# Starting the mLSTM heads of a hybrid decoder layer four half groups later, at a spacing of five instead of six

## Chip, cores and metric

One core of a Trainium2 chip. The metric is the device time of one launch in microseconds; three runs of the kernel before gave a median of 722.25 (720.71 to 722.97).

## What is computed

One step of one decoder layer, on 512 prompt tokens and 8 sample tokens (each with 1024 cached positions). All in float32, model width 1024.

```
xn = rmsnorm(x, ln1_w);  z = xn @ w_in            # q,k,v of MoBA (8 x 64), q,k,v of mLSTM (4 x 128), out-gate, gates
attn = moba_attention(q, k_all, v_all)            # prompt: causal; sample: own key + top-3 blocks of the paged cache
# mLSTM, per head: b = cumsum(log_sigmoid(f)); D[t,s] = b[t]-b[s]+i[s], m = running max, W = exp(D-m)
h = ((q k^T * W) v + decay q C) / max(|den|, exp(-m));  C_new, n_new, m_new are outputs
h = rmsnorm(h) * mlstm_norm_w * sigmoid(om)
x = x + concat(attn, h) @ w_out
x = x + square(relu(rmsnorm(x, ln2_w) @ w_up)) @ w_down;  y = rmsnorm(x, lnf_w)
```

Outputs are y for prompt and sample, the new keys and values, and C, n and m of all mLSTM heads, for the prompt (C 128 x 128 and n 128 for each of four heads) and for each sample.

## The kernel before

Each float32 product of the large matrices is made of three reduced products (high x high, high x low, low x high: L895 to L897, in `three`). The input projection has 28 column groups of 128, the output projection 8. Each group is worked in two halves of the tokens (256 and 264 columns), so there are 72 half groups, numbered 0 to 71 (`HALVES`); `half_gemm` does one. Half groups 0 to 55 are the input projection. The groups come in the order q, k, v of attention, then q, k, v of mLSTM head 0 (groups 12 to 14), of head 1 (15 to 17), of head 2 (18 to 20), of head 3 (21 to 23), then the four of the out-gate. A head's v is therefore whole after half group 29, 35, 41 or 47.

All other work of the first half of the kernel hangs on this numbering. `plan()` writes out by hand a list of named tasks for each half group. The programs of TensorE, VectorE, ScalarE and GpSimd each walk the same list, half group by half group: TensorE does the half group's product and then the tasks of that number; VectorE first takes the half group's result out of its PSUM bank (L2476) and then does its part of the tasks (and, for groups under 20, `weight_lo` of a later weight group, L1484); ScalarE does `split` (`weight_hi`, L1477) and then its part. Nothing is reordered at run time: each engine goes on in this order, and waits on semaphores where it must. SyncE walks a list of loads of its own (`loads()`): weight units, the cache pages of the samples (key pages first, then value pages), x again for the residual.

Results of tasks go through four PSUM banks, `scr`, given out in turn in the order of the tasks (`JOBS`, `open_job`). A task's job needs the bank of the fourth job before it to be empty. The projections rotate over three banks of `acc`.

The tasks of one mLSTM head `h`, with their place behind the start `s` of the head: `ml_m` (s, L1106: row of the running maximum; ScalarE makes the decay matrix `mA` of it, L1668, GpSimd cuts it to a triangle, L1983), `ml_k` (s+1, L1117: k times q; VectorE multiplies it into `mA`, L2253), `tokm` (s+3, L941: k and v turned to token rows), `ml_o` (s+4, L1130: `mA` times v; VectorE divides and makes the mean of squares, L2266 to L2277), `ml_n` and `ml_kw` (s+5: GpSimd's root, L1901; VectorE L2282, L2286), `ml_mc` (s+6, L1146: the new C and n; VectorE L2294, L2295; ScalarE then issues the store of C, L1679, and for the last head that of n of all heads from `nc_col`, L1681), `ml_t` (s+7, L1139; ScalarE L1674). `ml_m` of the next head stands at s+5 of this one in the list's code.

Around them, unchanged by the diff: the attention of the prompt (`att_s` L1211, `att_p`, `att_t` L1224, `att_o` L1236, in four tiles from half groups 13, 22, 30 and 37), the scores of the samples against the key pages (`score` on GpSimd L1949, `kred` on VectorE L2178), their choice of blocks in half groups 31 to 35 (`gate` L1152 and on VectorE L2301 to L2323, `mx_t` L1157, `own` L1163, `mx_b`), the products with the value pages `pv` of sample b in two halves (L1186, at half groups 36 and 37 for sample 0 up to 52 and 53 for sample 7; as a page has been used, SyncE loads the same page of the next sample over it), and the mLSTM step of the samples, `sm_c`, `sm_r`, `sm_rt`, in half groups 49 to 54: VectorE updates a state (L2203), ScalarE issues its store (L1643, 256 KB each) and copies the result row (`sm_rows`), TensorE turns it (L1082).

Of the kernel before, what the change touches and what calls it, by code (L numbers as in the profile page):

```python
# [125 lines left out]
def chunk_slot(n):  # L126

    return 8 + 11 * n // 16


def pv_slot(b):

    return 36 + 12 * b // 5
# [5 lines left out]
def plan():  # L139

    tasks = [[] for _ in range(N_HALVES)]

    def at(s, *names):
        tasks[s] += names

    for n in range(4):
        at(0, ("xn", n))
    at(1, ("rstd", 1), ("par2",), ("square", 0), ("square", 1))
    at(3, ("gates", 1), ("rstd", 0))
    at(4, ("gates", 0), ("qs_tok",))  # L150
    at(5, ("qb", 0), ("qb", 1), ("rows_f",), ("rows_sum",))
    at(6, ("rows_max",), ("rows_M",))
    at(7, ("rows_s",), ("rows_end",))
    at(9, ("gcols",))
    for t in range(4):
        at(11 + 2 * t, ("tokk", t))
        at((18, 20, 23, 32)[t], ("tokv", t))
        s = ATT[t]
        for n in range(3):
            at(s + n, ("att_s", t, n))  # L160
        for e in range(2):
            at(s + 3 + e, ("att_p", t, e))
            at(s + 5 + e, ("att_t", t, e))
    at(18, ("ks_tok",))
    at(25, ("va_s",))
    at(34, ("states", 0))
    at(46, ("states", 4))
    at(31, ("gate",))
    at(32, ("mx_t",), ("own",))
    at(33, ("mx_b",))  # L170
    at(34, ("p_sum",))
    at(35, ("zsum",))
    for b in range(4):
        at(35, ("s_put", b))
    for b in range(NS):
        for r in range(2):
            at(pv_slot(b) + r, ("pv", b, r))
        if b < 4:
            at(pv_slot(b) + 2, ("s_put", b + 4))
    at(pv_slot(3) + 1, ("pv_mask", 0))  # L180
    at(pv_slot(3) + 2, ("pv_pick", 0))
    at(pv_slot(7) + 1, ("pv_mask", 1))
    at(pv_slot(7) + 2, ("pv_pick", 1))
    at(pv_slot(7) + 3, ("pv_end",))
    for n in range(4 * NS):
        at(chunk_slot(n), ("score", *divmod(n, 4)))
        at(chunk_slot(n) + 1, ("kred", *divmod(n, 4)))
        if n % 4 == 1 and n >= 5:
            at(chunk_slot(n), ("qb", n // 4 + 1)) if n // 4 + 1 < NS else None
    for h in range(MH):  # L190
        s = 27 + 6 * h
        if h == 0:
            at(s, ("ml_m", 0))
        at(s + 1, ("ml_k", h))
        at(s + 3, ("tokm", h))
        at(s + 4, ("ml_o", h))
        at(s + 5, ("ml_n", h), ("ml_kw", h))
        if h + 1 < MH:
            at(s + 5, ("ml_m", h + 1))
        at(s + 6, ("ml_mc", h))  # L200
        at(s + 7, ("ml_t", h))
        at((51, 53, 55, 55)[h], ("om", h))
        at((52, 54, 55, 55)[h], ("om_mix", h))
    at(46, ("sm_prep",))
    at(48, ("vs_tok",))
    for b in range(NS):
        at(49 + b // 2, ("sm_c", b))
    for two in range(NS // 2):
        at(50 + two, ("sm_r", two))
        at(51 + two, ("sm_rt", two))  # L210
    at(54, ("sm_den",))
    at(55, ("sm_out",))
    at(56, ("sm_rs",), ("sm_end",))
    for s, j in ((60, 3), (61, 0), (61, 4), (62, 1), (62, 5), (63, 2), (63, 6), (64, 7)):
        if j == 0:
            at(s, ("xt_s",))
        at(s, ("xt", j))
    for j in range(KT):
        at(min(62 + j if j < LATE_X else 58 + 2 * j, N_HALVES - 1), ("x2", j))

    for t in range(4):
        at(ATT[t] + 8, ("att_o", t), ("mix_att", t))

    scratch = {
        "par2": 1, "rstd": 1, "xn": 1, "gates": 1, "gcols": 1, "qs_tok": 1, "qb": 1, "vs_tok": 1, "tokk": 1, "tokv": 1, "tokm": 2,
        "sm_prep": 2, "sm_c": 1, "sm_r": 1, "sm_rt": 1, "ml_m": 1, "ml_k": 3, "ml_o": 2, "ml_t": 1, "ml_mc": 1,
        "sm_den": 1, "sm_out": 2, "sm_rs": 1, "ks_tok": 1, "gate": 1, "mx_t": 1, "own": 1, "va_s": 1, "mx_b": 1,
        "zsum": 1, "att_s": 2, "att_t": 3, "att_o": 1, "pv_pick": 1, "pv_end": 1, "xt": 1, "xt_s": 1,
    }
    jobs = {}  # L230

    def job(*key):
        jobs[key] = len(jobs)

    job("param", 0)
    job("xs", 0)
    for n in range(4):
        job("x1", n)
    for names in tasks:
        for name in names:  # L240
            n = scratch.get(name[0], 0)
            for i in range(n):
                job(*name, i)
    for i in range(NT + 1):
        job("yt", i, 0)
    for part in range(2):
        job("ysum", part)
        for i in Y_TILES[part]:
            job("yt", i, 1)
    return tasks, jobs  # L250
# [122 lines left out]
N_DOWN = 16 * 6 + 16  # L373

TASKS, JOBS = plan()
LOADS = loads()

# [2398 lines left out]
```

How the kernel before makes its waits and increments, by code:

```python
        def open_job(pe, *key):  # L673
            n = JOBS[key]
            if n >= 4:
                pe.wait_ge(scr_free[n % 4], n // 4)
            return scr[:, n % 4, :]
# [1 line left out]
        def full(eng, *key):  # L679
            eng.wait_ge(s_scr_full, JOBS[key] + 1)
            return bank(*key)
# [4 lines left out]
        def evacuated(eng, *key):  # L686
            n = JOBS[key]
            eng.wait_ge(scr_free[n % 4], n // 4 + 1)
# [1 line left out]
        def page_used(eng, b, j):  # L690
            eng.wait_ge(s_pv_used, PAGES * b + j + 1)
# [43 lines left out]
        def lo_made(eng, n, i=0):  # L736
            if on_pool(n):
                eng.wait_ge(s_d_lo, pool_units(n + 1) + POOL_LOOP * i)
            else:
                eng.wait_ge(s_u_lo, n + 1 - pool_units(n + 1) + DVE_LOOP * i)
# [1 line left out]
        def raw_used(eng, r, i=0):  # L743
            first, n = RAW_FREE[r - 1] if r else 0, RAW_FREE[r]
            if any(on_pool(u) for u in range(first, n)):
                eng.wait_ge(s_d_lo, pool_units(n) + POOL_LOOP * i)
            if not all(on_pool(u) for u in range(first, n)):
                eng.wait_ge(s_u_lo, n - pool_units(n) + DVE_LOOP * i)
# [25 lines left out]
        @block.sync  # L775
# [4 lines left out]
            def unit(r):  # L780
                if r >= 2:
                    sp.wait_ge(s_w_lo_ok, 2 * (r - 1))
                for n in range(UNIT_PARTS[r]):
                    wide = 2 // UNIT_PARTS[r] * P
                    if r < N_IN // 2:
# [27 lines left out]
            sp.wait_ge(s_pt_in, 16)  # L814
            full(sp, "x1", 3)
            sp.wait_ge(s_x_sq_ok, 2)
            for j in range(4, PAGES):
```

## Time and profile before

| | |
|---|---|
| median of three runs | 722.25 us |
| the profiled execution | 722.32 us, of which the span on the core is 720.6 us |
| TensorE busy | 695.6 us of the span |
| VectorE, ScalarE, GpSimd busy | 450.9, 295.9, 313.9 us |
| mean granted clock of TensorE | 0.989 of full |
| moved by DMA | 100.41 MB |

The input projection ends about 302 us into the span; the output projection and the MLP fill the rest, nearly all of it TensorE. How to read the views: the windows give busy time of each engine in a stretch, the granted clock and the DMA engines' mean busy share; the waits name who was waited for; a timeline gives instructions in order, with the idle time ahead of them in brackets; the chain of waits is what ended last, followed backwards.

### The profile page before, as it was taken

The page shows a single profiled execution, that of the slowest core. Times are in us where ns is not written, and L with a number is a line of the kernel's source. Part 1 is how long each engine was busy: PE and PEld are TensorE (multiplying, and loading weights), DVE is VectorE, ACT ScalarE, POOL GpSimd, SP SyncE. Part 2 cuts the span into 40 slices and gives each one's busy share as a digit, 9 for nine tenths or more (in the row PEclk, how much of TensorE's full clock was granted, in tenths as well). Part 3 has the DMA queues.
Part 4 walks back from the last instruction along what each step waited for, and adds up shares of the span by engine and source line. Part 5 has one row for each costly group of instructions (what it writes and reads, how often), then busy time and mean ns, then how long its engine had stood idle before and what let it go on. Part 6 is the DMA issues. An engine that isn't in the chain of part 4 may idle for free.

```text
span 720.6 us, 15199 instructions
## 1 busy us (share of the span) xinstructions
PE 695.6 (97%) x5563; PEld 646.0 (90%) x5563; DVE 450.9 (63%) x894; ACT 295.9 (41%) x568; POOL 313.9 (44%) x229
## 2 busy tenths in 40 slices
PE   6989999999999999899989999999999999999996
PEld 6988788868778787699989999999999999999996
DVE  4497989875433347435688696765748567485133
ACT  6242643635352223126555534343353353444222
POOL 6227998912323144144436805325070441706531
PEclk9999899999999999999999999999999999999999
DMA  7726898834556859733301333323133131433103
GB/s 239 233 95 196 267 283 256 242 114 136 174 162 196 281 192 160 256 94 113 117 1 60 118 117 104 91 100 119 58 116 116 58 116 60 131 105 117 59 1 120
DMA packets 88633, 100.41 MB, mean 139 GB/s; under 512 B 5374, under 2 KB 64338, under 8 KB 88570
## 3 DMA queue, kind: packets, MB, share of 16 engines
q1 hardware_dynamic: 74566, 92.91, 41.2%
q10 hardware_dynamic: 14004, 6.67, 3.9%
q8 instruction: 39, 0.64, 0.4%
q14 instruction: 24, 0.20, 0.1%
HBM read 92.92 MB, written 6.64 MB: 138 GB/s over the span
## 4 chain that ended last, share of the span: by engine, by line
PE 82%; DVE 8%; ACT 3%; issue 2%; DMA 2%; POOL 1%; SPq 1%; ACTq 0%; DVEq 0%; POOLq 0%
PE acc L895 7%; PE acc L896 7%; PE acc L897 7%; PE acc L1399 5%; PE acc L1398 5%; PE acc L1400 5%; PE acc L1364 4%; PE acc L1365 4%; PE acc L1366 4%; PE scr L1399 3%; PE scr L1400 3%; PE scr L1398 3%; PE scr L1364 3%; PE scr L1365 3%; PE scr L1366 3%
## 5 line engine op out<-in xcount | busy, mean ns | idle before, releaser
L895 PE MATMUL acc<-act_hi,w_hi 128*128 128x256 f32 (+1 forms) x416 | 123.8, 298 | 1.2 <-DVE zT L2476 1.2
L896 PE MATMUL acc<-act_lo,w_hi 128*128 128x256 f32 (+1 forms) x416 | 119.1, 286 | 0.0
L897 PE MATMUL acc<-act_hi,w_lo 128*128 128x256 f32 (+1 forms) x416 | 118.7, 285 | 0.0
L1994 POOL TENSOR_TENSOR h_lo<-relu,h_hi 128x520 fp32r<-128x520 f32 x32 | 44.5, 1392 | 166.2 <-ACT h_hi L1785 165.8
L1949 POOL TENSOR_TENSOR prod<-kv,Qb 128x1024 f32<-128x1024 f32 x32 | 85.8, 2712 | 34.5 <-DVE S L2178 18.4
L1484 POOL TENSOR_TENSOR w_lo<-raw,w_hi 128x1024 fp32r<-128x1024 f32 x20 | 47.6, 2381 | 95.0 <-ACT w_hi L1477 95.0
L895 PEld LDWEIGHTS acc<-act_hi,w_hi 128*128 128x128 f32 x416 | 80.1, 193 | 8.6 <-issue 5.7
L896 PEld LDWEIGHTS acc<-act_lo,w_hi 128*128 128x128 f32 x416 | 80.3, 193 | 0.0
L897 PEld LDWEIGHTS acc<-act_hi,w_lo 128*128 128x128 f32 x416 | 80.0, 192 | 0.0
L2495 DVE TENSOR_TENSOR xT<-acc,xT 128x260 f32<-128x260 f32 x64 | 26.4, 427 | 54.9 <-PE acc L1400 54.9
L2476 DVE TENSOR_TENSOR zT<-acc,rstd 128x264 f32<-128x264 f32 (+1 forms) x56 | 23.5, 423 | 52.4 <-PE acc L897 49.7
L1398 PE MATMUL acc<-h_hi,w_hi 128*128 128x260 f32 x176 | 49.9, 283 | 0.0
L1399 PE MATMUL acc<-h_lo,w_hi 128*128 128x260 f32 x176 | 49.7, 283 | 0.0
L1400 PE MATMUL acc<-h_hi,w_lo 128*128 128x260 f32 x176 | 49.6, 282 | 0.0
L1477 ACT ACTIVATE w_hi<-raw 128x1024 fp32r<-128x1024 f32 x36 | 37.8, 1055 | 27.6 <-PE acc L897 23.2
L1773 ACT ACTIVATE w_hi<-w_sum 128x512 fp32r<-128x512 f32 x35 | 21.4, 628 | 66.0 <-DVE w_sum L2510 51.0
L2001 POOL TENSOR_TENSOR w_lo<-raw,w_hi 128x512 fp32r<-128x512 f32 x21 | 31.0, 1490 | 38.0 <-ACT w_hi L1773 38.0
L1784 ACT ACTIVATE relu<-relu 128x520 f32<-128x520 f32 x32 | 20.3, 636 | 65.4 <-DVE relu L2585 65.4
L2178 DVE TENSOR_REDUCE S<-prod 128x16 f32<-128x1024 f32 x32 | 38.3, 1211 | 7.4 <-POOL prod L1949 7.4
L1399 PE MATMUL acc<-h_lo,u_hi 128*128 128x260 f32 x144 | 40.8, 283 | 0.0
L1398 PE MATMUL acc<-h_hi,u_hi 128*128 128x260 f32 x144 | 40.7, 282 | 0.0
L1399 PE MATMUL scr<-h_lo,w_hi 128*128 128x260 f32 x144 | 40.7, 282 | 0.0
(422 smaller groups left out, 2314.6 us busy)
## 6 DMA issues: line engine op xcount, KB each, us to landing
kv<-in_cache_k_dram SPq DMA_DIRECT2D x64, 256.0 KB, 3.5
kv<-in_cache_v_dram SPq DMA_DIRECT2D x64, 256.0 KB, 3.2
raw<-in_w_up_dram SPq DMA_DIRECT2D x16, 1024.0 KB, 5.4
raw_d<-in_w_down_dram SPq DMA_DIRECT2D x12, 1024.0 KB, 5.1
raw<-in_w_in_dram SPq DMA_DIRECT2D x14, 512.0 KB, 5.7
raw<-in_w_in_dram SPq DMA_DIRECT2D x7, 1024.0 KB, 6.9
x_tok<-in_x_prompt_dram SPq DMA_DIRECT2D x8, 512.0 KB, 8.3
raw<-in_w_out_dram SPq DMA_DIRECT2D x4, 1024.0 KB, 7.4
```

The costliest lines, as they stand in the source:

```text
L895: pe.matmul(out, w_hi[:, slot, k, :], hi[k][:, cols], start=(n == 0), stop=False)
L896: pe.matmul(out, w_hi[:, slot, k, :], lo[k][:, cols], start=False, stop=False)
L897: mm = pe.matmul(out, w_lo[:, slot, k, :], hi[k][:, cols], start=False, stop=(n == KT - 1))
L1364: pe.matmul(out, u_hi[n % RING][:, k, :], hi[k], start=(k == 0), stop=False)
L1365: pe.matmul(out, u_hi[n % RING][:, k, :], lo[k], start=False, stop=False)
L1366: mm = pe.matmul(out, u_lo[n % RING][:, k, :], hi[k], start=False, stop=(k == 3))
L1398: pe.matmul(out, w[0], h_hi[:, k, cols], start=first, stop=False)
L1399: pe.matmul(out, w[0], h_lo[:, k, cols], start=False, stop=False)
L1400: mm = pe.matmul(out, w[1], h_hi[:, k, cols], start=False, stop=last)
L1484: eng.tensor_tensor(w_lo[:, slot, :, :], raw[:, r_slot, :, side * P:(side + 1) * P], w_hi[:, slot, :, :].bitcast(F32), ALU.subtract).then_ ...
L1949: pool.tensor_tensor(prod[:, n % 2, :].rearrange("p (j n) -> p j n", j=2), kv[:, 2 * c:2 * c + 2, :], Qb[:, b % 2:b % 2 + 1, :].to_broadca ...
L1994: pool.tensor_tensor(h_lo[:, t, :], relu2[:, t % 2, :], h_hi[:, t, :].bitcast(F32), ALU.subtract).then_inc(s_hs_lo, 1)
```

## The change

The start of head h is half group 31 + 5h instead of 27 + 6h, so the starts go from 27, 33, 39, 45 to 31, 36, 41, 46. All eight tasks of a head move with its start. Nothing else of the list changes; the banks of `scr` are given out in the new order.

```diff
     for h in range(MH):
-        s = 27 + 6 * h
+        s = 31 + 5 * h
         if h == 0:
             at(s, ("ml_m", 0))
         at(s + 1, ("ml_k", h))
         at(s + 3, ("tokm", h))
         at(s + 4, ("ml_o", h))
         at(s + 5, ("ml_n", h), ("ml_kw", h))
         if h + 1 < MH:
             at(s + 5, ("ml_m", h + 1))
         at(s + 6, ("ml_mc", h))
         at(s + 7, ("ml_t", h))
```

One place where the spacing shows: `ml_m` of head h + 1 keeps its place at s+5 of head h. Before, that was one half group ahead of the start of head h + 1; now it is at it.

## Rows read from the trace of the kernel before

**Rows 1.** The page, part 1: engine, busy us, share, instructions.

```profile
PE 695.6 (97%) x5563; PEld 646.0 (90%) x5563; DVE 450.9 (63%) x894; ACT 295.9 (41%) x568; POOL 313.9 (44%) x229
```

**Rows 2.** TensorE's waits, 100 to 330 us: who for whom, total us, times, longest.

```profile
PE acc L1186 <- DMA kv<-in_cache_v_dram: 1.9, 2, 1.7
PE acc L895 <- DVE mix L2243: 1.0, 1, 1.0
```

**Rows 3.** TensorE's timeline, half groups 30 to 32: start, us, line, operands, [idle before].

```profile
144.99 1.09 PE L941 MATMUL scr<-ident,zT 128*128 128x128 f32 x8
153.23 2.40 PE L1130 MATMUL scr<-vm_tok,mA 128*128 128x129 f32 x20
160.09 0.63 PE L941 MATMUL scr<-ident,zT 128*128 128x128 f32 x4 [0.55 <-DVE m_h L2270]
163.67 0.60 PE L1163 MATMUL scr<-own_prod,even 128*128 128x32 f32 x4 [2.38 <-DVE nmax L2406]
164.20 0.49 PE L1106 MATMUL scr<-M_split,both 36*128 36x512 f32 x1
```

**Rows 4.** Windows: us, then PE, PEld, DVE, ACT, POOL busy, clock, DMA share, GB/s.

```profile
165.00:170.00 5.00, 5.00 (x29) 4.79 (x28) 2.57 (x6) 2.76 (x9) 1.02 (x4) 0.66 0.55 150
```

**Rows 5.** VectorE's timeline, half groups 28 to 32.

```profile
141.06 1.68 DVE L1484 TENSOR_TENSOR w_lo<-raw,w_hi 128x1024 fp32r<-128x1024 f32 x1
153.43 0.69 DVE L2301 TENSOR_REDUCE gate<-scr 128x256 f32<-128x512 f32 x1
158.83 0.19 DVE L2323 TENSOR_TENSOR own_prod<-zT 128x32 f32<-128x32 f32 x1
158.93 0.16 DVE L2266 SCALAR_TENSOR_TENSOR m_den<-scr,g_col 128x2 f32<-128x2 f32 x1
162.42 0.17 DVE L2277 TENSOR_SCALAR m_rs<-m_ss 128x4 f32<-128x4 f32 x1
```

**Rows 6.** GpSimd's timeline: six score products in a row, 122 to 138 us.

```profile
122.25 16.05 POOL L1949 TENSOR_TENSOR prod<-kv,Qb 128x1024 f32<-128x1024 f32 x6 [0.26 <-DVE S L2178]
```

**Rows 7.** TensorE's timeline: value products of samples 3 and 4, first halves.

```profile
226.61 1.06 PE L1186 MATMUL acc<-kv,S_wide 128*32 128x512 f32 x8
237.39 1.06 PE L1186 MATMUL acc<-kv,S_wide 128*32 128x512 f32 x8
```

**Rows 8.** The page, part 6: DMA issues of the value pages: KB, median us to landing.

```profile
kv<-in_cache_v_dram SPq DMA_DIRECT2D x64, 256.0 KB, 3.2
```

**Rows 9.** TensorE's timeline: value products of samples 6 and 7, second halves.

```profile
274.23 1.06 PE L1186 MATMUL acc<-kv,S_wide 128*32 128x512 f32 x8
290.07 1.05 PE L1186 MATMUL acc<-kv,S_wide 128*32 128x512 f32 x2 [1.72 <-DMA kv<-in_cache_v_dram]
291.31 1.66 PE L1186 MATMUL acc<-kv,S_wide 128*32 128x512 f32 x2 [0.20 <-DMA kv<-in_cache_v_dram]
```

**Rows 10.** The chain of waits, 262 to 300 us: its longest piece.

```profile
280.14 11.13 DMA kv<-in_cache_v_dram
```

**Rows 11.** Windows, 285 to 295 us, columns as in Rows 4.

```profile
285.00:290.00 5.00, 3.35 (x23) 2.29 (x22) 1.87 (x8) 0.41 (x1) 0.11 (x1) 1.00 0.97 138
290.00:295.00 5.00, 4.73 (x24) 1.62 (x25) 1.37 (x3) 0.26 (x1) 0.00 (x0) 0.66 1.03 367
```

**Rows 12.** ScalarE's timeline with its DMA queue (ACTq), 277 to 295 us.

```profile
277.19 0.46 ACTq L1681 DMA_DIRECT2D out_dram<-nc_col  x1
277.68 1.13 ACTq L1643 DMA_DIRECT2D out_dram<-Cs_z  x2
285.37 6.79 ACTq L1643 DMA_DIRECT2D out_dram<-Cs_b  x2
294.74 0.38 ACT L1544 ACTIVATE sm_rows<-scr 128x256 f32<-128x256 f32 x1 [9.33 <-PE scr L1074]
```

**Rows 13.** DMA packets by size, 262 to 277 us and 277 to 280 us.

```profile
DMA packets 3513, 4.17 MB, mean 278 GB/s; under 512 B 205, under 2 KB 2253, under 8 KB 3512
DMA packets 822, 0.62 MB, mean 205 GB/s; under 512 B 388, under 2 KB 567, under 8 KB 822
```

## The prediction, made before the changed kernel was run

> **What bounds the kernel.** I read the page's busy times first: TensorE is busy 695.6 of the 720.6 us span [rows 1], so a change of order alone can only win back idle time of TensorE or time in which its clock is low. The diff moves work; it neither adds nor removes an instruction. So next I read who TensorE waits for in the stretch of the heads, and then, for each such place, the timelines of the engine named.
>
> There are two places. In half groups 31 and 32 TensorE waits 0.55 us, 0.3 us and 2.38 us for VectorE [rows 3], and the clock is then granted at 0.66 on average in the next 5 us [rows 4]: 3.4 us of them at its lower level (1.2 instead of 2.4 GHz), a loss of 1.7 us. In half group 53 it waits 1.9 us for value pages of sample 7 [rows 2, 9], and the clock again reads 0.66 [rows 11], another 1.7 us. The third wait, 1.0 us, is for the end of the sample chain (L2243). I call the first two A and B; with their clocks they hold 3.2 + 1.7 = 4.9 us and 1.9 + 1.7 = 3.6 us.
>
> **Part A, heads away from the gate of the samples.** VectorE's chain there is: the block choice of the samples from 153.43 to about 159.0 (5.5 us), then head 0's divisions and mean of squares from 158.93 to 162.59 (3.7 us), then 0.3 us of emptying `acc`, then `att_s`, after which L1163's bank is free [rows 5, 3]. The change takes the 3.7 us out of it, since `ml_o` of head 0 moves from 31 to 35. But it also takes work from TensorE ahead of the same place: `tokm` of head 0 (1.0 us), `ml_o` (2.4) and `ml_m` of head 1 (0.4) go behind half group 32 [rows 3]: 3.8 us. `ml_m` and `ml_k` of head 0 (0.4 and 2.2 us) come from 27 and 28 to 31 and 32. So TensorE comes early as well, and the question is which of the two is late.
>
> I followed both with the durations of the trace. The scores set the pace until half group 30: GpSimd does six products in a row, 2.7 us each, to 138.3 [rows 6]. Without the 1.0 us of `mA` triangles the last two end at 144.0, and VectorE's last `kred` at about 145.9. ScalarE's exponentials and its copy of the attention output, VectorE's 0.7 us for it and 1.2 us of `weight_lo`, `acc` and `att_s` bring VectorE to its gate work at 149.6 instead of 153.4. It ends at 155.1, and `att_s` of half group 32 at 156.1 and 156.7. TensorE has finished the product of half group 32 by 153.0 and `tokv` by 154.6. It then waits 0.5 us for `mx_t`, 0.9 for `own`, 0.2 for the first bank of `ml_k` and 0.5 for the second (that bank holds `tokv`, which ScalarE copies only after the exponentials). A further wait of some 0.7 us instead of 0.2 comes at `att_t` in half group 28, as VectorE's copy does not come earlier. The product of half group 33 begins at about 159.4 instead of 164.6: 5.2 us earlier, of which 3.8 are work put off. Rounded down for VectorE's `weight_lo` at half group 28, which took 1.68 us [rows 5] and may be slower beside GpSimd, the gain is 1.2 us. It is below the 3.2 us of idle time, since the 5.5 us of block choice stay where they are. The bounds: a loss of 1 us (if VectorE's part does not come earlier at all than 151.5), and a gain of 3.2. I keep the low clock after it: some 2 us of waits remain within 5 us. If it goes, that is 1.7 us more.
>
> **The middle, half groups 36 to 49.** TensorE has no wait there now, and each engine's order inside a head stays. I went through the banks of `scr` in the new order: the closest is half group 42, with `att_t`, `ml_mc`, `ml_k` in a row, where a bank comes back about 1 us ahead of its use. What gets tighter is the value pages. SyncE may overwrite a page when it has been used. Between the first halves of samples 3 and 4 there are 10.8 us [rows 7]; `ml_o` and `ml_m` leave (2.8 us) and `tokm` and `ml_t` come (1.5), so 9.5 us remain. The last of four pages was issued 5.9 us after the start of the products that free them [rows 9, 10] and a page lands in 3.2 us [rows 8]: 9.1 us, against 9.5 plus 0.75 until it is needed. I cost this at nothing; if the cover goes, it is up to 1 us there and as much at the first half of sample 6, where 12.5 us shrink to about 11.
>
> **Part B, the store of n.** With `ml_mc` of head 3, ScalarE issues the store from `nc_col`: 128 x 4 values of 4 bytes, each a run of its own. It is issued at 277.19 [rows 12], and small packets jump from 205 in 15 us to 388 in 3 us [rows 13]. From 280 to 290 us the DMA engines are busy by their records, yet move little: 138 GB/s at a share of 0.97 from 285 to 290, against 367 at 1.03 right after [rows 11]. In just this stretch a value page needs 11.13 us to land instead of 3.2 [rows 10, 8], and TensorE waits for it. All stores of sample states behind the store of n are slow as well: the last pair holds ScalarE's DMA queue for 6.79 us [rows 12].
>
> The change puts `ml_mc` of head 3 from 51 to 52. The pages of sample 7 that are late now are asked for after the second half of sample 6, which stays in 51. Measured from the start of the first half of sample 6 (half group 50), I get: `ml_o` in 50, second half at 7.8, its four pages issued from 9.6 to 13.7 and landed by 17; first half of sample 7 at 13.5, `ml_mc` at 14.5 to 15.6, the store of n issued at 16.6 to 17.6; second half of sample 7 at 20.2. So the pages are there 3 us before they are needed, and the slow stretch begins behind them. Sample stores 0 to 3 also go out ahead of it rather than 0 and 1 alone. What lies in the slow stretch then is states 4 to 7, a unit of `w_out` and x for the residual, none of them needed for 20 us. That saves 1.9 us of wait, and with no wait the clock should hold: 3.6 us. Against it, the bank for `sm_r` in half group 52 is now that of `ml_mc`, which VectorE frees late: 0.5 us. Net 3.1. Bounds: nothing (if the small stores are not the cause), and 3.6.
>
> The Trainium skill ("DMA: Bandwidth & Descriptors", Specifications) says that below 512 B the DMA engine does a read-modify-write. The trace agrees in so far as the slow stretch follows 512 runs of 4 bytes; it cannot show the mechanism. The same page (Queues, rings and completion order) says that each engine takes turns between its queues; by this the store would slow SyncE's pages wherever it falls beside them, and only its time against the pages counts, which is what I use.
>
> **Sum.** 722.3 (span and what lies around it) - 1.2 - 3.1 = 718.0 us. The profiled execution is at the median of 722.25, so nothing is to be converted. The wait of 1.0 us at L2243 stays: its chain is in half groups 54 to 56, which do not change.
>
> **Rivals.** (1) Both clocks hold: 718.0 - 1.7 = 716.3. For it: A's waits are shorter and split up. Against: VectorE is still the late one. (2) The small stores are not the cause of B, only the amount of state stores and loads, and the pages are as late as now, with 0.4 us less cover (`ml_t` leaves, `ml_mc` comes ahead): 722.3 - 1.2 = 721.1 and up to 721.5. For it: DMA share is near 1 from 265 to 275 already. Against: the rate is at its lowest when packets are fewest. (3) Slower: ScalarE's queue. The state stores of half group 53 stand ahead of the copy of `sm_rows` on ScalarE, and TensorE needs that copy in half group 54. Now the queue is free at 292.2, 15 us after the store of n, and the copy is made at 294.74 without harm [rows 12]. After, the store of n is 9 us later in the order, and TensorE wants the copy at 26 on the scale above. If the queue is held 15 us again, it comes at 32: 6 us of wait and 1.7 of clock, 718.0 + 7.7 = 725.7. It decides from 9 us of holding on, and costs 1 us for each us more. Against it: only four state stores stand behind the store of n then instead of six, so the queue should hardly fill. (4) The diff makes nothing of A or loses 1 us there and meets the short page gap: 719.2 to 721.
>
> **Chances.** Forecast 0.42 (718.0, from 716.8 to 719.5); both clocks 0.17 (716.3); the store is not the cause 0.18 (721.3); ScalarE's queue 0.11 (721 to 726, 723.5 in the middle); A or the middle worse 0.12 (720). A measurement of this kernel can tell 0.3% from no change, 2.2 us, so faster is below 720.1, slower above 724.4. Faster: 0.42 + 0.17 + half of the last = 0.66. Slower: 0.05 of the queue, and 0.03 for a page or bank I followed wrongly: 0.08. Same: 0.26. For 8 in 10 the range runs from 715.6 to 722.4; below are cases in which A's waits vanish too, above is most of the queue case.
>
> **What would show it.** A right: the block choice starts near 149.6 and TensorE's waits by half group 32 are of `mx_t`, `own` and `ml_k`, together 2 to 2.5 us. B right: no wait for value pages in half group 53, the store of n issued after the last value page, and a low rate of some 10 us behind it. Wrong: pages still landing in 11 us with the store of n behind them; a wait of `sm_rt` (L1082) for ScalarE in half group 54; a wait at L1186 in half group 45 or 50.

## The result, and the profile of the changed kernel

| | before | changed |
|---|---|---|
| median | 722.61 us (720.71 to 725.14, 4 runs) | 714.61 us (714.21 to 717.32, 4 runs) |
| ratio | | 0.9895, 95% interval 0.9874 to 0.9915 |
| the profiled execution | 722.32 us, span 720.6 | 717.32 us, span 715.6 |

The change makes the kernel 1.05% faster, 8.0 us. The forecast was 718.0 with a range down to 715.6: the sign was right, the size was not. In a later batch the same two kernels stood at 714.55 and 720.81 us (below, `again`).

The profiled execution of the changed kernel is the slowest of its four. It has waits of 1.3 and 0.8 us for VectorE's `mix` at half group 56, where the second profile (`again`, 715.08 us, span 713.4) has one of 1.0, as before [rows 2], and one more stretch of low clock later on (0.77 from 370 to 375 us). So the account below is made on the second profile, and rows of the first are shown where both agree.

The page of the changed kernel, part 1 (engine, busy us, share, instructions; it answers to [rows 1]):

```profile
PE 690.6 (97%) x5563; PEld 643.4 (90%) x5563; DVE 448.0 (63%) x894; ACT 296.1 (41%) x568; POOL 313.6 (44%) x229
```

TensorE's waits from 100 to 330 us in the changed kernel (columns as in [rows 2]):

```profile
PE acc L895 <- DVE mix L2243: 1.3, 1, 1.3
PE scr L1157 <- DVE page_max L2321: 1.0, 1, 1.0
PE scr L1163 <- DVE nmax L2406: 0.8, 1, 0.8
PE acc L895 <- DVE mix L2442: 0.8, 1, 0.8
PE scr L1224 <- DVE pT_a L2424: 0.5, 1, 0.5
PE scr L1117 <- ACT v_tok L1544: 0.2, 1, 0.2
```

The row for the value pages (L1186) is gone. At the block choice, the waits of 0.55, 0.3 and 2.38 us [rows 3] have become 1.0 (L1157), 0.8 (L1163) and 0.2 (L1117): 3.2 us in all before, 2.0 after. To see what each is worth I compare the starts of the products of half groups 26, 53 and 54, since at 54 the same work is behind TensorE in both kernels. TensorE's timeline of the kernel before (start, us, line, operands), half groups 26, 34, 53 and 54:

```profile
123.37 0.39 PE L895 MATMUL acc<-act_hi,w_hi 128*128 128x256 f32 x1
170.53 0.37 PE L895 MATMUL acc<-act_hi,w_hi 128*128 128x256 f32 x1
284.12 0.39 PE L895 MATMUL acc<-act_hi,w_hi 128*128 128x264 f32 x1
294.54 0.58 PE L895 MATMUL acc<-act_hi,w_hi 128*128 128x256 f32 x1
```

and of the changed kernel:

```profile
122.42 0.39 PE L895 MATMUL acc<-act_hi,w_hi 128*128 128x256 f32 x1
163.70 0.39 PE L895 MATMUL acc<-act_hi,w_hi 128*128 128x256 f32 x1
281.50 0.39 PE L895 MATMUL acc<-act_hi,w_hi 128*128 128x264 f32 x1
286.98 0.39 PE L895 MATMUL acc<-act_hi,w_hi 128*128 128x256 f32 x1
```

and of its second profile, half groups 26, 53 and 54:

```profile
122.84 0.39 PE L895 MATMUL acc<-act_hi,w_hi 128*128 128x256 f32 x1
281.96 0.39 PE L895 MATMUL acc<-act_hi,w_hi 128*128 128x264 f32 x1
287.43 0.39 PE L895 MATMUL acc<-act_hi,w_hi 128*128 128x256 f32 x1
```

- Up to half group 26 nothing is changed: 123.37 - 122.84 = 0.5 us are the execution's own.
- From 26 to 53: 160.75 before, 159.12 after. That is 1.6 us less, of which 0.5 is `ml_t` of head 3, which now comes behind 53. So part A and the middle together gained 1.1 us.
- From 53 to 54: 10.42 before, 5.47 after, the 0.5 of `ml_t` in it. Part B gained 5.45 us.
- Behind 54: 720.6 - 294.5 = 426.1 and 713.4 - 287.4 = 426.0 us. Nothing.

The sum is 7.1 us of the 7.2 between the two spans. The first profile has the same 286.98 - 281.50 = 5.48 us from 53 to 54, and loses 2.6 us behind it. By these profiles part A gave what was forecast (1.2), part B 5.4 us instead of 3.1. What part A is worth when the clock behaves otherwise is told below at `e2`.

The DMA engines and the clock in the changed kernel (windows, columns as in [rows 4]) at part A and part B:

```profile
155.00:160.00 5.00, 4.40 (x14) 2.80 (x15) 2.59 (x10) 2.00 (x5) 0.00 (x0) 0.76 0.18 53
285.00:290.00 5.00, 5.00 (x54) 3.91 (x46) 1.51 (x4) 2.94 (x5) 0.84 (x1) 1.00 1.21 198
290.00:295.00 5.00, 5.00 (x39) 3.96 (x38) 3.35 (x10) 0.13 (x1) 1.54 (x1) 1.00 0.97 58
```

Compare [rows 11]. The slow stretch of the DMA engines is still there, 58 GB/s at a share of 0.97; it has moved to 290 to 295 us, and TensorE is busy for all of it.

### The profile page after: what moved, and what is told of

The parts are those of the page before. It is cut to its first block, busy times and chain, and to the rows that moved or that the text cites. A ratio compares the mean times of both kernels' runs of the same rounds, so it can differ in the third digit from the quotient of the medians.

```text
span 715.6 us, 15200 instructions
## 1 busy us (share of the span) xinstructions
PE 690.6 (97%) x5563; PEld 643.4 (90%) x5563; DVE 448.0 (63%) x894; ACT 296.1 (41%) x568; POOL 313.6 (44%) x229
## 4 chain that ended last, share of the span: by engine, by line
PE 78%; DVE 10%; ACT 4%; POOL 3%; issue 3%; DMA 1%; ACTq 0%; SPq 0%; DVEq 0%; POOLq 0%
PE acc L895 6%; PE acc L896 6%; PE acc L897 6%; PE acc L1399 5%; PE acc L1398 5%; PE acc L1400 5%; PE acc L1364 4%; PE acc L1366 4%; PE acc L1365 4%; PE scr L1399 3%; PE scr L1400 3%; PE scr L1398 3%; PE scr L1364 3%; PE scr L1365 3%; PE scr L1366 3%
## 5 line engine op out<-in xcount | busy, mean ns | idle before, releaser
L896 PE MATMUL acc<-act_lo,w_hi 128*128 128x256 f32 (+1 forms) x416 | 117.6, 283 | 0.0
L1949 POOL TENSOR_TENSOR prod<-kv,Qb 128x1024 f32<-128x1024 f32 x32 | 85.9, 2717 | 33.5 <-DVE S L2178 16.6
L896 PEld LDWEIGHTS acc<-act_lo,w_hi 128*128 128x128 f32 x416 | 78.7, 189 | 0.0
L897 PEld LDWEIGHTS acc<-act_hi,w_lo 128*128 128x128 f32 x416 | 78.5, 189 | 0.0
```

The costliest lines, as they stand in the source:

```text
L896: pe.matmul(out, w_hi[:, slot, k, :], lo[k][:, cols], start=False, stop=False)
L897: mm = pe.matmul(out, w_lo[:, slot, k, :], hi[k][:, cols], start=False, stop=(n == KT - 1))
L1949: pool.tensor_tensor(prod[:, n % 2, :].rearrange("p (j n) -> p j n", j=2), kv[:, 2 * c:2 * c + 2, :], Qb[:, b % 2:b % 2 + 1, :].to_broadca ...
```

## Experiments

Each kernel differs from the one before, or from the changed one, by the diff shown. "Before" is measured in the same batch on the same chip. The theory: A is worth 1.2 us (2.9 if the clock holds) and B hangs on the place of the store of n against the value pages, not on the heads. The rival: the amount of other transfers makes the pages late, and all the gain comes from the heads' new spacing.

### again: the changed kernel once more

> The changed kernel once more, beside the others. Its profiled execution took 717.3 us, the three timed ones 714.2 to 714.6, while before stood at 722.3 in its profile and 720.7 to 725.1 timed. If the traces tell the whole of the gain (the wait for value pages and the low clock behind it gone, 3.6 us; 0.2 us at the block choice; 1.1 us given back in half group 56; the rest a start that differs from run to run), the timed gain is 3 to 5 us. If there is a second gain that the one profile hides, such as the low clock behind the block choice appearing in some executions only, it stays at 7 to 8 us.

Measured: 714.55 us (714.27 to 716.45), before 720.81 (719.66 to 723.26), ratio 0.9913 (0.9898 to 0.9927). The changed kernel is where it was; the kernel before is 1.8 us faster here. So the gain is 6.3 us in this batch and 8.0 in the first; 6.3 lies between the two outcomes that had been expected (3 to 5, or 7 to 8).

### e1_n_store_late: the kernel before, the store of n alone moved

```diff
 # ScalarE, ml_mc
     act.dma_start(C_prompt[0, 0, h, :, :], C_stage[:, h, :]).then_inc(s_out_C, 16)
-    if h == MH - 1:
-        act.dma_start(n_prompt[0, 0].rearrange("h d -> d h"), nc_col[:, :]).then_inc(s_out_C, 16)
...
     for what, e in PHASES[:3]:
         phase(what, e)
+    act.dma_start(n_prompt[0, 0].rearrange("h d -> d h"), nc_col[:, :]).then_inc(s_out_C, 16)
     with act.Fori(0, 2) as i:
```

> The kernel before with one thing moved: the store of n (128 x 4 values of 4 bytes) is issued after the third phase of the MLP instead of with ml_mc of head 3. Theory: this store is what makes the value pages of sample 7 late; without it the wait of 1.9 us at L1186 and the low clock behind it are gone, about 3.6 us less than before (718.7), less up to 1 us given back by the end of the sample chain in half group 56. Rival: the amount of state stores and page loads is what makes them late; then nothing moves (722) and pages still take some 11 us to land.

Measured: 717.69 us (717.41 to 718.95) against 720.81, ratio 0.9956 (0.9943 to 0.9969); on another chip (e1_again) 718.01 (717.4 to 718.34) against 723.61, 0.9919 (0.9891 to 0.9947).

> The kernel before with the store of n late, on the chip of this batch, to set against before on the same chip. Its gain was 3.1 us on a chip where before took 720.8, while the schedule alone (e4) gained 5.4 on one where before took 723.2. If the chip's memory sets how long the pages are held up, the gain goes with the time of before: 5 us or more where before takes 723, about 3 where it takes 721. If the two edits differ by themselves, e1 stays at 3.

No head is moved, and 3.1 and 5.6 us are gained. Windows and TensorE's timeline of e1, half groups 53 and 54:

```profile
285.00:290.00 5.00, 5.00 (x58) 3.69 (x50) 2.94 (x12) 0.91 (x2) 0.56 (x1) 1.00 0.99 315
285.07 0.39 PE L895 MATMUL acc<-act_hi,w_hi 128*128 128x264 f32 x1
290.11 0.39 PE L895 MATMUL acc<-act_hi,w_hi 128*128 128x256 f32 x1
```

The DMA engines move 315 GB/s where they moved 138 [rows 11], and from product 53 to product 54 it is 5.04 us instead of 10.42. The rival (amount of transfers) falls: all other transfers are as before. Where 3.6 us or a little less was expected, the two batches gave 3.1 and 5.6. e1 itself takes the same time in both, so the difference lies in the kernel before. That the gain goes with the time of `before` was one of the two outcomes expected; that the chip's memory is the reason is not shown.

### e2_after_n_late: the changed kernel with the same late store

The diff is that of e1, on the changed kernel.

> The changed kernel with the store of n issued after the third phase of the MLP. Theory: in the changed kernel the store already lies behind the last value page, and nobody waits for what it slows, so this is the same as the changed kernel within 1 us. Rival: the slow stretch still costs (w_out, x for the residual, state stores) and this is faster by 1 us or more.

Measured: 714.54 us (714.29 to 715.48), ratio 0.9908 (0.9895 to 0.9922) to 720.81: the same as the changed kernel (714.55). Where the change has put the store of n, nobody pays for it.

e1 and e2 were measured in one batch, neither has a hold-up of the pages, and they differ only in the places of the heads: 717.69 - 714.54 = 3.15 us. So the heads are worth more here than the 1.1 us of the account above. From product 26 to product 54 their profiles take 167.30 and 164.59 us, 2.7 apart, and 1.7 of that is clock: behind the block choice e1 spends 6.8 us at the lower level, e2 and the two profiles of the changed kernel 3.4, and so does the first profile of the kernel before.

### e3_n_store_early: the changed kernel with the store of n put back beside the pages

The values of heads 0 to 2 (384 of 512) are stored in half group 51, ahead of the state stores there, and head 3's with its `ml_mc` in 52.

```diff
 # ScalarE, sm_r
+    if two == 1:
+        act.dma_start(n_prompt[0, 0, 0:3].rearrange("h d -> d h"), nc_col[:, 0:3]).then_inc(s_out_C, 16)
     for b in (2 * two, 2 * two + 1):
...
     if h == MH - 1:
-        act.dma_start(n_prompt[0, 0].rearrange("h d -> d h"), nc_col[:, :]).then_inc(s_out_C, 16)
+        act.dma_start(n_prompt[0, 0, 3:4].rearrange("h d -> d h"), nc_col[:, 3:4]).then_inc(s_out_C, 16)
```

> The changed kernel with n of heads 0 to 2 (384 of the 512 values of 4 bytes) stored in half group 51, ahead of the state stores there, where the whole store stood in the kernel before; head 3's part goes with ml_mc in 52. The order of all other work is that of the changed kernel. Theory (the small stores slow the pages of sample 7): the wait at L1186 in half group 53 is back, 2 to 5 us slower than the changed kernel. Rival (it is the order of the heads that freed the pages): same as the changed kernel within 1 us.

Measured: 716.79 us (716.16 to 718.84), before 723.21, ratio 0.9912 (0.9894 to 0.9931). That is 2.2 us slower than the changed kernel, which was not run in this batch but stood at 714.61 and 714.55 in two others. ScalarE's queue, the chain's longest piece, TensorE's wait and a window:

```profile
268.84 0.38 ACTq L1642 DMA_DIRECT2D out_dram<-nc_col  x1
269.37 11.31 DMA kv<-in_cache_v_dram
PE acc L1186 <- DMA kv<-in_cache_v_dram: 1.0, 1, 1.0
275.00:280.00 5.00, 4.69 (x27) 2.59 (x25) 3.53 (x12) 1.27 (x2) 4.17 (x3) 1.00 0.82 90
```

The store issued at 268.84 brings back the page of over 11 us and the wait, now one half group earlier. In the profile it takes 10.11 us from product 52 to product 53, where the second profile of the changed kernel takes 6.71: 3.4 us lost, with the clock at 1.00. With the heads in their new places and the store in its old one, the hold-up follows the store. It costs less than before: the clock held, there were 384 values instead of 512, and the pages met them at another point; these three were not taken apart, and why the timed loss is below 3.4 us isn't known.

### e4_last_head_only: the kernel before, head 3 one half group later

```diff
-        s = 27 + 6 * h
+        s = (27, 33, 39, 46)[h]
...
-            at(s + 5, ("ml_m", h + 1))
+            at((27, 32, 38, 45)[h + 1], ("ml_m", h + 1))
```

> Part B by the schedule alone: heads start at 27, 33, 39 and 46, ml_m one half group ahead of its head as before; only head 3 moves, by one half group. Theory: no wait for value pages in half group 53, the block choice as before; gain over before as that of e1, 3 to 5 us. With part A alone (1.4 us) it should add up to the 6.3 us of the whole change if the two are independent, so 4.9; if only 3.1 come, the two parts together hold 1.8 us that neither has alone.

Measured: 717.81 us (716.64 to 718.11), before 723.21, ratio 0.9927 (0.9912 to 0.9941). Moving one head by one half group gains 5.4 us. TensorE's timeline of half groups 53 and 54, and a window:

```profile
283.51 0.39 PE L895 MATMUL acc<-act_hi,w_hi 128*128 128x264 f32 x1
288.99 0.39 PE L895 MATMUL acc<-act_hi,w_hi 128*128 128x256 f32 x1
290.00:295.00 5.00, 5.00 (x37) 4.01 (x36) 2.25 (x7) 2.17 (x4) 2.38 (x1) 1.00 1.17 67
```

From product 53 to 54 it takes 5.48 us as in the changed kernel, with no wait for pages and the slow stretch behind 290 us.

### e5_first_heads_only: heads 0 to 2 moved, head 3 left

Heads 0 and 1 start as in the changed kernel, head 2 at 40 instead of 41. Of head 3 only `ml_m` moves, from 44 to 45.

```diff
-        s = 27 + 6 * h
+        s = (31, 36, 40, 45)[h]
...
-            at(s + 5, ("ml_m", h + 1))
+            at((31, 36, 40, 45)[h + 1], ("ml_m", h + 1))
```

> Part A alone: heads start at 31, 36, 40, 45, so that head 3 and its ml_mc with the store of n stay where they were (45, 51), and only heads 0 to 2 are later; ml_m of the next head at its start. Theory by the traces: the wait for value pages stays; part A gives 0.2 us of idle time plus the low clock where it goes, so 0 to 2 us less than before. Rival (A is the larger part, hidden by the one profile): 4 us or more less than before.

Measured: 719.45 us (716.18 to 720.95) against 720.81, ratio 0.9974 (0.9959 to 0.9988); on another chip (e5_again) 720.38 (719.15 to 722.02) against 723.61, 0.9955 (0.9939 to 0.9971).

> Heads 0 to 2 alone once more, for a second trace: the first showed no low clock behind the block choice, all others of the changed order 3.4 us of it. If it comes and goes from execution to execution, this trace may have it; timed, 1 to 2 us less than before, since the store of n still stands among the pages.

So heads 0 to 2 are worth 1.4 and 3.2 us; 1 to 2 had been expected the second time. Not all of the 3.2 need be part A: in e5's second profile the wait for pages stays too, but it takes 9.82 us from product 53 to 54 with the clock at 1.00 behind it, against 10.4 to 11.5 in the kernel before. In the batch of `again`, e1 (3.1) and e5 (1.4) add up to 4.5 us, where the whole change gave 6.3: with the store of n late the heads are worth 3.15 us (e1 to e2), with the store among the pages 1.4. Why these differ isn't known. The first profile of e5 shows both parts. Its wait for value pages stays, its clock behind the block choice holds, and from half group 26 to 34 it takes 39.70 us:

```profile
PE acc L1186 <- DMA kv<-in_cache_v_dram: 2.3, 1, 2.3
155.00:160.00 5.00, 4.08 (x20) 2.89 (x21) 3.66 (x12) 2.00 (x5) 0.00 (x0) 1.00 0.19 52
122.69 0.39 PE L895 MATMUL acc<-act_hi,w_hi 128*128 128x256 f32 x1
162.39 0.39 PE L895 MATMUL acc<-act_hi,w_hi 128*128 128x256 f32 x1
```

The kernel before takes 47.16 us for that, the changed one 41.28, and 4.7 us of each difference are work that comes later (3.8, and 0.9 of `ml_mc` of head 0). That leaves 1.2 us for the changed kernel, with the low clock, and 2.8 for e5, without it. In e5's second profile the low clock is there again.

### e6_choice_later: the changed kernel with the users of the block choice one half group later

```diff
-    at(32, ("mx_t",), ("own",))
-    at(33, ("mx_b",))
-    at(34, ("p_sum",))
-    at(35, ("zsum",))
+    at(33, ("mx_t",), ("own",))
+    at(34, ("mx_b",))
+    at(35, ("p_sum",))
+    at(36, ("zsum",))
...
-        at(s + 1, ("ml_k", h))
+        at(s + 1 + (h == 0), ("ml_k", h))
```

> The changed kernel with the block choice's follow-up one half group later: mx_t and own in 33 instead of 32, mx_b in 34, p_sum in 35, zsum in 36, and ml_k of head 0 in 33. Theory: the rest of part A is TensorE coming to mx_t and own before VectorE has finished 5.5 us of block choice; with the product of half group 33 in between, the waits of 1.0, 0.8 and 0.2 us and the low clock that goes with them are gone: 2 to 4 us less than the changed kernel. Rival: VectorE's chain only moves, TensorE waits as long one half group later or at the first value products, and the time is that of the changed kernel within 1 us.

Measured: 711.22 us (710.28 to 712.2), before 723.61 (721.48 to 726.38), ratio 0.9825 (0.98 to 0.9849). That is 3.3 us below the changed kernel and the fastest version here. The only one of TensorE's waits above 0.6 us that is left in 100 to 330 us, the window that was at 0.76, and the timeline of the three steps:

```profile
PE acc L895 <- DVE mix L2243: 1.0, 1, 1.0
155.00:160.00 5.00, 5.00 (x33) 4.03 (x32) 4.91 (x16) 3.18 (x8) 0.00 (x0) 1.00 0.11 12
156.98 0.27 PE L1157 MATMUL scr<-ident,page_max 128*64 128x128 f32 x1
157.09 0.53 PE L1163 MATMUL scr<-own_prod,even 128*128 128x32 f32 x4
157.45 2.50 PE L1117 MATMUL scr<-zT 128*128 128x512 f32 x8
```

The three waits (1.0 + 0.8 + 0.2 = 2.0 us) and the loss by the low clock (1.7) are gone, 3.7 us by the rows against 3.3 measured. That the two are so close is in part luck: from product 26 to product 53 e6 takes 154.37 us against 159.12 in `again`, 4.75 less, and behind product 54 it takes 1.3 us more (the clock reads 0.67 from 365 to 370 us, 1.00 in `again`). The waits and the clock account for 3.7 of the 4.75; the rows named don't show the rest. This is the rest of part A that the change leaves lying: VectorE's 5.5 us of block choice have a full product of TensorE more to run beside.

### e7_n_runs_16B: the kernel before, the store of n in runs of 16 bytes

The same 2 KB from the same buffer at the same place in the order, to the same 2 KB of the output; each partition writes its four values side by side (so n has its elements in another order).

```diff
-    act.dma_start(n_prompt[0, 0].rearrange("h d -> d h"), nc_col[:, :]).then_inc(s_out_C, 16)
+    act.dma_start(n_prompt[0, 0].rearrange("h d -> (h d)").rearrange("(p f) -> p f", f=MH), nc_col[:, :]).then_inc(s_out_C, 16)
```

> The kernel before, with the store of n at its place and of its size (2 KB), but written as 128 runs of 16 bytes that follow each other, so n_prompt comes out in another order of its elements. Theory: what holds up the pages is the count of small scattered values; with a quarter of the pieces, half group 53 loses a quarter of the 5.4 to 6.5 us or less: 4 us or more below before. Rival: any store of this kind between the state stores does it, whatever its runs: same as before within 1 us.

Measured: 717.38 us (717.09 to 717.77), before 723.35, ratio 0.9924 (0.9904 to 0.9943). That is 6.0 us less, the time of e1. ScalarE's queue, a window, and the landing of the value pages in that stretch:

```profile
278.27 0.46 ACTq L1681 DMA_DIRECT2D out_dram<-nc_col  x1
286.37 1.41 ACTq L1643 DMA_DIRECT2D out_dram<-Cs_b  x2
285.00:290.00 5.00, 5.00 (x58) 3.65 (x51) 3.15 (x11) 0.91 (x2) 1.11 (x2) 1.00 0.91 305
DMA to landing us min/median/max: 2.9/3.9/4.7
```

The store is issued at the old place, and nothing behind it is slow: the pair of state stores holds ScalarE's queue for 1.41 us, not 6.79 [rows 12].

### e8_n_one_head: a quarter of the values at the old place

```diff
 # ScalarE, ml_mc, in half group 51
-        act.dma_start(n_prompt[0, 0].rearrange("h d -> d h"), nc_col[:, :]).then_inc(s_out_C, 16)
+        act.dma_start(n_prompt[0, 0, 3:4].rearrange("h d -> d h"), nc_col[:, 3:4]).then_inc(s_out_C, 16)
...
     for what, e in PHASES[:3]:
         phase(what, e)
+    act.dma_start(n_prompt[0, 0, 0:3].rearrange("h d -> d h"), nc_col[:, 0:3]).then_inc(s_out_C, 16)
```

> The kernel before, with only head 3's n (128 values of 4 bytes, 512 bytes apart from nothing, so one after the other) stored in half group 51, and that of heads 0 to 2 after the third phase of the MLP. Theory by count: a quarter of the values, a quarter of the hold-up, which the 3 us between a page's normal landing and its use cover: no wait at L1186, time as e1 (718). Rival: the first few small writes already do it: pages land in 11 us, time as before.

Measured: 721.26 us (720.52 to 723.02), before 723.35, ratio 0.9978 (0.9963 to 0.9992). I had expected the hold-up to shrink with the count, to about 718. It did not: the store is issued at 277.87, and ScalarE's queue, the window and the chain's longest piece are:

```profile
285.93 6.96 ACTq L1643 DMA_DIRECT2D out_dram<-Cs_b  x2
285.00:290.00 5.00, 4.82 (x28) 3.04 (x27) 2.43 (x10) 0.91 (x2) 0.68 (x1) 1.00 0.58 60
279.10 12.22 DMA kv<-in_cache_v_dram
```

128 runs of 4 bytes hold a page 12.22 us and the store queue 6.96; 128 runs of 16 bytes hold neither. So it is not the number of runs that tells e7 from e8 but their length, or what goes with it: runs of 4 bytes also start 4 bytes apart in the output, those of 16 bytes 16 apart, and no run separates the two. The rows of packets agree that the count does not decide: from 277 to 290 us there are 636 packets under 512 B in the kernel before, 322 in e7, 251 in e8 and 176 in e1. From product 53 to 54 e8 takes 8.66 us, against 10.4 to 11.5 in four profiles of the kernel before and 5.0 in e1 and e7.

## Why the prediction was right or wrong

**What bounds the kernel: right.** The gain came from idle time and low clock alone. But TensorE's busy time fell too, from 695.6 to 690.6 us with as many matmuls and loads: part of what the page counts as busy is low clock and, as shown under part B, wait.

**Part A: the mechanism right, the size as far as the low clock lets it be said.** The block choice was expected to start at 149.6 us and started at 148.64, in an execution that was 0.95 us earlier already at half group 26; `own_prod` came at 154.09, 5.5 us later:

```profile
148.64 0.68 DVE L2301 TENSOR_REDUCE gate<-scr 128x256 f32<-128x512 f32 x1
154.09 0.18 DVE L2323 TENSOR_TENSOR own_prod<-zT 128x32 f32<-128x32 f32 x1
```

The waits were put at 0.5 (`mx_t`), 0.9 (`own`), 0.2 + 0.5 (`ml_k`) and 0.7 (`att_t`), and are 1.0, 0.8, 0.2 and 0.5. The gain of 1.2 with the low clock and 1.7 more without it are both to be seen: 1.2 in the changed kernel, 2.8 in e5. Which of the two an execution gets is not fixed by the order. The stretch of low clock behind the block choice was 3.4, 6.8, 3.4 and 3.4 us in four profiles of the same kernel before, and 0 and 3.4 in two of e5. In e1 (twice), e7 and e8, whose order is that of the kernel before up to there, it was 6.8 or 6.9 us each time, in e4 3.5. The prediction took the 3.4 us of its one profile for given on both sides; against 6.8 the same change of order is worth 1.7 us more, as e1 and e2 show. So the 1.2 us fits the profiles it was read from, and that the clock behaved alike in them is luck. e6 takes the waits away, and its one profile has no low clock there.

**The middle: right.** No wait at L1186 in half groups 45 or 50, none at a bank of `scr` between 36 and 49. The short page gap held.

**Part B: the mechanism right, the size wrong.** The scale from the first half of sample 6 was 7.8, 13.5, 16.6 to 17.6 and 20.2 us. TensorE's timeline of the changed kernel (samples 6 and 7, both halves) and ScalarE's queue:

```profile
264.44 1.07 PE L1186 MATMUL acc<-kv,S_wide 128*32 128x512 f32 x8
272.20 1.06 PE L1186 MATMUL acc<-kv,S_wide 128*32 128x512 f32 x8
277.82 1.06 PE L1186 MATMUL acc<-kv,S_wide 128*32 128x512 f32 x8
280.79 0.77 ACTq L1681 DMA_DIRECT2D out_dram<-nc_col  x1
284.60 1.06 PE L1186 MATMUL acc<-kv,S_wide 128*32 128x512 f32 x8
286.30 1.35 ACTq L1643 DMA_DIRECT2D out_dram<-Cs_b  x2
```

That is 7.8 and 13.4, then 16.4 for the store, and 20.2. The pages are in. Landing of the value pages issued from 270 to 284 us, first in the kernel before, then in the changed one:

```profile
DMA to landing us min/median/max: 2.8/3.1/11.1
DMA to landing us min/median/max: 2.5/2.8/4.1
```

The slow stretch comes behind them: 114, 56 and 59 GB/s in the three windows of 2.5 us from 287.5 to 295 us. It begins 7 us after the store was issued, in the kernel before it was 3 us (124 and 50 GB/s from 280 to 285).

The term that failed is the first of "saves 1.9 us of wait, and with no wait the clock should hold: 3.6 us". The 1.9 us is the idle time ahead of the matmuls. The view that counts is the row of the weight loads (PEld), which I had not read. Each matmul here is a pair: a load of its small operand (`S_wide`, 128x32), then the pass of the value page (128x512) over it. The program waits for the page ahead of the pair, so the load is held too, although it does not read the page:

```profile
290.06 0.14 PEld L1186 LDWEIGHTS acc<-kv,S_wide 128*32 128x32 f32 x2 [2.63 <-DMA kv<-in_cache_v_dram]
```

The matmul of the same moment has 1.72 us of idle time ahead of it [rows 9]. The load's wait in the kernel before, 270 to 300 us (who for whom, total us, times, longest):

```profile
PEld acc L1186 <- DMA kv<-in_cache_v_dram: 3.7, 2, 2.6
```

and in its second profile, taken on the chip of e3 and e4:

```profile
PEld acc L1186 <- DMA kv<-in_cache_v_dram: 4.8, 2, 3.7
```

3.7 + 1.7 of clock = 5.4 us, which is what e1 (10.42 - 5.04) and the changed kernel (5.45) took out. So the step that failed is the size of this one term: 3.7 us of wait where the prediction had 1.9. The second profile took 11.5 us from product 53 to product 54, so it lost 11.5 - 5.0 = 6.5 us, and its row gives 4.8 + 1.7 = 6.5. e8 lost 8.66 - 5.0 = 3.6 us, with 3.2 us in its row and no low clock. Over all eight profiles with a late page (four of the kernel before, e3, e5 twice, e8) the load's wait and the loss by the clock come within 0.4 us of what was lost from product to product; the matmul's wait and the same clock fall short by 1.5 to 2.4 us. That 1.9 was too little could be seen in [rows 9]: two late matmuls are drawn there 1.05 us long and the next two, partly at the low clock, 1.66, where eight undisturbed ones take 1.06 together. Part of the wait is drawn as busy time of the matmul. The second failure is small and of the same sign: the bank wait of 0.5 us for `sm_r` did not come. With 5.4 in place of 3.1 the sum is 722.3 - 1.2 - 5.4 = 715.7; the second profile of the changed kernel, which belongs to 715.08, began 0.5 us earlier. The timed median of 714.6 lies 0.6 us below the 715.2 that this leaves, which is not accounted for.

The hold-up itself differs by execution. Three more profiles of the kernel before (724.2, 723.15 and 721.82 us) were taken to see whether it is sometimes shorter, which would explain why e1 gained only 3.1 us beside 5.4 in the traces. It was not: the four profiles give 10.4, 11.5, 11.0 and 10.9 us from product 53 to 54, a loss of 5.4 to 6.5 us, each with a low clock behind it.

**Rivals.** (1), both clocks hold: part B's does, part A's does not in the changed kernel's profiles. (2), the small stores are not the cause: fallen, by e1, e3 and e7. (3), ScalarE's queue: it did not fill, the last pair of state stores holds it 1.35 us. (4), A or the middle worse: no. In the chances, 0.42 + 0.17 + half of 0.12 is 0.65, not 0.66; nothing hangs on it.

**What makes the store slow.** The Trainium skill ("DMA: Bandwidth & Descriptors", Specifications) puts at 512 B the size below which an engine does a read-modify-write. Runs of 16 bytes lie below it as runs of 4 do, and 128 of them hold up nothing that these profiles show (305 GB/s, pages in 2.9 to 4.7 us). Its rule cannot tell e7 from e8; the measurement decides, and what does tell them apart inside the DMA engines no run here shows. The prediction's other reading, that the store slows the pages wherever it falls beside them, held for runs of 4 bytes (e3, e8) and not for the same 2 KB in runs of 16 (e7).

**What stays open.** The median of the kernel before differs by batch: 722.61, 720.81, 723.21, 723.61 and 723.35 us. The kernels without a wait for pages agree: the changed one 714.61 and 714.55, e1 717.69 and 718.01. No profile of the kernel before was taken in the batch of 720.81, and e5's profile from that batch has the same 10.5 us from product 53 to 54. So why the kernel before is 2.5 us faster there isn't settled. Also open is why TensorE lost less to e8's 128 runs (8.66 us from product to product against 10.4 to 11.5), when one page was held as long, and how few such runs suffice; fewer weren't tried.

## What to carry over

Size TensorE's wait for a late tile by the weight load's row too: the load is the first of the pair that the wait holds, and the matmul's idle time understated it here (1.9 against 3.7 us). Check the sum against the starts of two products that enclose it. Where a transfer takes several times its usual time, look at what small packets were issued a few us ahead of it, on any queue; moving one store of 2 KB gave here 3.1 and 5.6 us, where rearranging all heads gave 6.3 and 8.0. Writing it in runs of 16 bytes at its old place gave 6.0. And where an engine off the bound sets a wait (VectorE's 5.5 us of block choice), give it one more product of the bound engine to run beside before anything else is rearranged: that was worth another 3.3 us.

## What was not expected of the hardware

- One store of 128 runs of 4 bytes each, 512 bytes in all, slows the other transfers of the core: a page of 256 KB lands in 12.2 us instead of 3 to 4, a pair of state stores holds its queue 6.96 us instead of 1.4, and the DMA engines move 60 GB/s. A store of 512 such runs gives the same picture (11.1 to 12.4 us, 76 to 156 GB/s from 285 to 290 us in four profiles). A store of 128 runs of 16 bytes, 2 KB in all, at the same place leaves 305 GB/s.

- The stretch of low clock after 3.2 us of waits (the kernel before: 3.4 or 6.8 us) or 2.0 us (e5: 0 or 3.4) differs between executions of one program, so a single profile can't say whether a change has removed it.
